# A feed-forward's gate and up products by seven block products for eight, on one Trainium2 core

## The chip, the core and the metric

The kernel runs on one core of a Trainium2 chip. The metric is the device time of one execution in microseconds (us); lower is better. A run of a kernel gives one such time, and a profiled execution gives a trace besides.

## What is computed

One layer of a hybrid decoder block for 512 tokens of width 2048, in float32. A vector `c` is turned into six modulation vectors (shift, scale and gate of the two halves). The first half is a token mixer with three head groups (pooling, gated linear attention, sparse attention) and an output projection. The second half, in which most of the change lies, is a SwiGLU feed-forward network of hidden width 5632:

```python
mod = silu(c) @ w_mod + b_mod
sh_a, sc_a, g_a, sh_f, sc_f, g_f = split(mod, 6)
x = x + g_a * (mixer(modulate(rms_norm(x, norm_mix_gain), sh_a, sc_a)) @ w_out)
hf = modulate(rms_norm(x, norm_ffn_gain), sh_f, sc_f)     # h * (1 + scale) + shift
gate_h, up_h = split(hf @ w_ffn_in, 2)                     # 2048 -> 2 x 5632
x = x + g_f * ((silu(gate_h) * up_h) @ w_ffn_out)          # 5632 -> 2048
```

## The kernel before

Everything is kept transposed: 128 features on the partitions, the 512 tokens along the row. Every number that enters a product is split into a high part of the engine's shorter float32 format (fp32r) and the low part that is left, and `passes` (L496) makes three matmuls for one: high by high, low by high, high by low.

**Weights.** They come as *units* of 128x512 (four tiles of 128x128). SyncE (queue SP) loads two at a time, 512 KB, into the eight slots of `raw` (`load_units`, L302), ScalarE copies a unit into one of four slots of `whi` (its high part, L1011), POOL subtracts it for `wlo` (L387), TensorE uses the unit as stationary tiles against 512 columns of tokens: 4 tiles x 3 passes = 12 matmuls (`weight_unit`, L910). Semaphores tie them: `unit_hi`, `unit_ready`, `unit_used`.

**The feed-forward.** Its hidden width is cut into 11 groups of four tiles (512 columns of gate, 512 of up). A group takes 16 units of gate, 16 of up and 16 of down: 48. The first group's gate and up (the *entry*) run while the normalized activations are being made: for each of 16 feature tiles VectorE makes the value (`hf_value`, L1796), ScalarE its high part, VectorE its low part (L1806). Then a loop of ten passes (L988) follows: one gate tile of the next group, 16 down tiles of the group before, and the other seven gate and up tiles. After the loop come the last 16 down tiles. In the loop VectorE has the multiply of gate and up (L1814), the low part of the hidden values (`huL`, L1819) and the addition of each down tile to the residual (`add_down`, L1838).

**The modulation.** The product of `c` and `w_mod` has its weights (24 *quarters* of 512 columns, 8 loads of 512 KB each) stream through four slots of `modw`. VectorE (`mod_step`, L1349, 16 steps of 128x512 for a quarter) or POOL multiplies each row by its `c` and accumulates. TensorE adds up the partitions (`sum_columns`, L621), VectorE adds the bias (`finish_mod`, L1440). Quarters 15 to 21 and half of 22 go on VectorE beside the output projection, 8 steps behind each of its 15 first tiles. The rest of 22 and all of 23 go into the entry. The last two, 22 and 23, are half of `g_f`, which is first needed at the first down tile.

**The compressed keys.** In the input projection VectorE takes the gathered blocks of keys and then of values (`gt`, L1578, 16 operations each). TensorE makes a small two-layer product of each between its projection steps (the counter `n` of its steps runs to some 120), and VectorE normalizes the keys (L1583 to L1591).

The order on each engine is the order in which the program writes its instructions; there is no scheduler.

Of the kernel before, what the change touches and what calls it, by code (L numbers as in the profile page):

```python
# [13 lines left out]
P = 128  # L14
D = 2048
S = 512
T = S // P
KD = D // P
U = 512
# [17 lines left out]
SPLIT = 4  # L37

# [32 lines left out]
def layer_kernel(nc, xt, wstream, mstream, vecs, rows, tabs, cmp_tab, up, pool_w, w1, w2, out):  # L71
    with ExitStack() as ctx:
# [5 lines left out]
        def at(name, shape, dt=F32, offset=None):  # L78
# [112 lines left out]
        hfH = at("hfH", [P, KD, S], F32R, abase)  # L191
        hfL = at("hfL", [P, KD, S], F32R, abase + KD * S * 4)
        x1T = at("x1T", [P, KD, S], F32, pbase)
        uT = at("uT", [P, KD, S], F32, pbase + 4 * KD * S)
        huH = at("huH", [P, 4, S], F32R, pbase + 4 * KD * S)
        huL = at("huL", [P, 4, S], F32R, pbase + 4 * (KD * S + 4 * S))
        x1sq = at("x1sq", [P, 2, S], F32, tab_base)
        diag = at("diag", [P, T, P], F32, tab_base + 4 * 2 * S)
        gsil = at("gsil", [P, 2, S], F32, tab_base + 4 * 3 * S)
        hfull = at("hfull", [P, 2, S], F32, tab_base + 4 * 5 * S)  # L200
# [39 lines left out]
        gate_done, gate_saved, up_saved, h_hi, h_lo, y_done, y_added = (sem(n) for n in (  # L240
            "gate_done", "gate_saved", "up_saved", "h_hi", "h_lo", "y_done", "y_added"))
# [53 lines left out]

        @block.sync
        def _(sp):
# [38 lines left out]
            with sp.Fori(0, 10) as i:  # L336
                for s in range(4):
                    load_units(4 * i + 16 + s, s)
            load_units(56, 0)
            load_units(57, 1)  # L340
# [13 lines left out]
            with sp.Fori(0, 7) as i:  # L354
                for s in range(4):
                    load_units(4 * i + 78 + s, (s + 2) % 4)
                    load_mod(8 * i + 124 + 2 * s, 2 * s % 4)
                    load_mod(8 * i + 125 + 2 * s, (2 * s + 1) % 4)
            for j in range(106, 124):
                load_units(j, j % 4)  # L360
                if j < 108:
                    load_mod(2 * j - 32, (2 * j - 32) % 4)
                    load_mod(2 * j - 31, (2 * j - 31) % 4)
                if 114 <= j < 118:
                    load_mod(2 * j - 44, (2 * j - 44) % 4)
                    load_mod(2 * j - 43, (2 * j - 43) % 4)
            with sp.Fori(0, (UNITS // 2 - 124) // 4) as i:
                for s in range(4):
                    load_units(4 * i + 124 + s, s)
            for j in range(124 + (UNITS // 2 - 124) // 4 * 4, UNITS // 2):  # L370
                load_units(j, j % 4)

# [6 lines left out]
        def _(pool):  # L379
# [103 lines left out]
            low_parts((U_OUT + 4) // 8, UNITS // 8)  # L483
            for u in range(UNITS // 8 * 8, UNITS):
                low_part(u)

# [5 lines left out]
        def _(pe):  # L492
# [250 lines left out]
            def beside(n):  # L743
# [36 lines left out]
                elif n in MOD_SUMS_IN:  # L780
                    if n == MOD_SUMS_IN[0]:
                        pe.wait_ge(c_saved, 1)
                    sum_columns(8 + MOD_SUMS_IN.index(n), 7)
# [173 lines left out]
            def hf_ready(k):  # L957
                return f_ready, k + 1

            for kq in range(4):  # L960
                for p in range(3):
                    for b in range(2):
                        n = 6 * kq + 2 * p + b
                        weight_unit(U_FFN + n, n % 4, 2 * p + b, kq, hfH, hfL, KD, hf_ready)
                        if n in (13, 22):
                            sum_columns({13: 22, 22: 23}[n], 6)
            pe.wait_ge(mod_read, 25)
            for b in range(2):
                for kq in range(4):
                    weight_unit(U_FFN + 24 + 4 * b + kq, kq, 6 + b, kq, hfH, hfL, KD)  # L970

            def gate_tile(u, n, p):
                pe.wait_ge(gate_saved, n - 1)
                for kq in range(4):
                    weight_unit(u + kq, kq, 2 * (p % 2), kq, hfH, hfL, KD)
# [985 lines left out]
```

## Time and profile before

| what | value |
|---|---|
| median of 3 runs | 2517.69 us (2516.99 to 2521.54) |
| profiled execution | 2524.11 us |
| its span | 2522.3 us, mean granted TensorE clock 0.981 |
| TensorE busy | 2453.7 us (97%), 11645 matmuls |
| VectorE busy | 909.6 us (36%) |
| ScalarE busy | 807.6 us (32%) |
| POOL busy | 1227.3 us (49%) |
| first matmul of the feed-forward | at 1050.36 us |
| DMA over the span | 316.03 MB, mean 125 GB/s |

The span is the time that the trace covers; the execution's own time is 1.8 us longer. Busy time is summed over the span, so it says nothing on any one stage. A granted clock of 1.00 is TensorE's higher level, 2.4 GHz. In the rows further down a time ahead of a row is counted from the span's start; "[2.35 <-PE ps L926]" means that the engine stood idle for 2.35 us before and that TensorE's line 926 released it.

### The profile page before, as it was taken

What the parts mean: (1) busy time and instruction counts of PE and PEld (TensorE: products, weight loads), DVE (VectorE), ACT (ScalarE), POOL (GpSimd) and SP (SyncE); (2) the same over time, 40 slices, a digit from 0 to 9 for tenths busy, and PEclk for the clock granted to TensorE, in tenths of its full rate; (3) what the DMA queues carried; (4) which work ended last, traced back from release to release, by engine and by line L of the source; (5) the groups of instructions that cost most, each with busy time, mean ns of one, the idle gap of its engine ahead of it and who ended that gap; (6) DMA issues with size and microseconds to landing.
All of it is one profiled execution on the core that took longest, in us unless ns stands there. A gap on an engine that the chain in (4) does not pass through costs nothing.

```text
span 2522.3 us, 33133 instructions
## 1 busy us (share of the span) xinstructions
PE 2453.7 (97%) x11645; PEld 2017.0 (80%) x11645; DVE 909.6 (36%) x1358; ACT 807.6 (32%) x1528; POOL 1227.3 (49%) x958
## 2 busy tenths in 40 slices
PE   7989999997899999999999999999999999999999
PEld 5867787876899788788888888888888888888887
DVE  5836322376888588762011111111110202020202
ACT  5433232322667322332222222222222222222221
POOL 5843333446588344354444444444444444444443
PEclk7989999998999999999999999999999999999999
DMA  9832232565122577543333232332333332323333
GB/s 361 317 120 67 67 100 70 170 215 187 42 60 68 204 255 251 192 161 98 92 94 97 91 98 93 92 99 91 95 97 91 95 97 91 100 91 93 98 91 117
DMA packets 86227, 316.03 MB, mean 125 GB/s; under 512 B 9584, under 2 KB 10240, under 8 KB 84736
## 3 DMA queue, kind: packets, MB, share of 16 engines
q1 hardware_dynamic: 84240, 303.31, 37.0%
q10 hardware_dynamic: 1904, 11.62, 1.2%
q8 instruction: 52, 0.85, 0.1%
q14 instruction: 31, 0.25, 0.0%
HBM read 310.69 MB, written 4.19 MB: 125 GB/s over the span
## 4 chain that ended last, share of the span: by engine, by line
PE 78%; issue 11%; POOL 5%; DVE 4%; DMA 0%; ACT 0%; POOLq 0%; ACTq 0%; SPq 0%; DVEq 0%
PE ps L496 69%; POOL wlo L387 5%; PE ps L871 2%; PE ps L860 1%; PE ps L827 1%; DVE macc L1349 1%; PE ps L828 1%; PE ps L568 1%; PE ps L589 1%; DVE pacc L1374 1%; POOL pacc L408 1%; PE ps L926 0%; DVE xT L1395 0%; PE ps L621 0%; DVE biasT L1675 0%
## 5 line engine op out<-in xcount | busy, mean ns | idle before, releaser
L387 POOL TENSOR_TENSOR wlo<-raw,whi 128x512 fp32r<-128x512 f32 x696 | 929.4, 1337 | 1142.3 <-ACT whi L1011 892.0
L1011 ACT ACTIVATE whi<-raw 128x512 fp32r<-128x512 f32 x620 | 390.0, 632 | 1222.7 <-PE ps L496 1091.6
L496 PE MATMUL ps<-hfH,whi 128*128 128x512 f32 x1408 | 556.0, 395 | 1.7 <-DVE hfL L1806 1.7
L496 PE MATMUL ps<-hfH,wlo 128*128 128x512 f32 x1408 | 551.8, 392 | 0.0
L496 PE MATMUL ps<-hfL,whi 128*128 128x512 f32 x1408 | 546.8, 388 | 0.0
L496 PEld LDWEIGHTS ps<-hfH,wlo 128*128 128x128 f32 x1408 | 264.3, 188 | 61.8
L496 PEld LDWEIGHTS ps<-hfL,whi 128*128 128x128 f32 x1408 | 264.4, 188 | 58.3
L496 PEld LDWEIGHTS ps<-hfH,whi 128*128 128x128 f32 x1408 | 264.7, 188 | 56.3 <-DVE hfL L1806 2.3
L1838 DVE SCALAR_TENSOR_TENSOR x1T<-ps,modc,x1T 128x512 f32<-128x512 f32 x176 | 132.2, 751 | 454.3 <-PE ps L496 454.3
L1814 DVE TENSOR_TENSOR hfull<-gsil,ps 128x512 f32<-128x512 f32 x44 | 30.2, 687 | 706.4 <-PE ps L496 706.2
L496 PE MATMUL ps<-huH,whi 128*128 128x512 f32 x704 | 279.1, 397 | 0.5 <-DVE huL L1819 0.5
L496 PE MATMUL ps<-huH,wlo 128*128 128x512 f32 x704 | 279.1, 396 | 0.0
L496 PE MATMUL ps<-huL,whi 128*128 128x512 f32 x704 | 279.1, 396 | 0.0
L1349 DVE SCALAR_TENSOR_TENSOR macc<-modw,cact,macc 128x512 f32<-128x512 f32 x195 | 219.2, 1124 | 7.2 <-DMA modw<-in_mstream 0.5
L496 PE MATMUL ps<-whi,hmH 128*128 128x512 f32 x448 | 186.1, 415 | 5.5 <-DVE xs L1568 2.9
L496 PE MATMUL ps<-whi,hmL 128*128 128x512 f32 x448 | 179.5, 401 | 0.0
L496 PE MATMUL ps<-wlo,hmH 128*128 128x512 f32 x448 | 179.1, 400 | 0.0
L1081 ACT ACTIVATE whi<-raw 128x512 fp32r<-128x512 f32 x120 | 75.3, 630 | 265.2 <-PE ps L496 264.6
L496 PEld LDWEIGHTS ps<-huH,whi 128*128 128x128 f32 x704 | 132.6, 188 | 33.2 <-DVE huL L1819 1.0
L496 PEld LDWEIGHTS ps<-huH,wlo 128*128 128x128 f32 x704 | 132.6, 188 | 32.3
L496 PEld LDWEIGHTS ps<-huL,whi 128*128 128x128 f32 x704 | 132.6, 188 | 32.3
L496 PEld LDWEIGHTS ps<-whi,hmH 128*128 128x128 f32 x448 | 85.6, 191 | 29.0 <-issue 4.1
(283 smaller groups left out, 3040.1 us busy)
## 6 DMA issues: line engine op xcount, KB each, us to landing
raw<-in_wstream SPq DMA_DIRECT2D x370, 512.0 KB, 3.6
modw<-in_mstream SPq DMA_DIRECT2D x160, 512.0 KB, 4.9
modx<-in_mstream SPq DMA_DIRECT2D x32, 512.0 KB, 6.1
xT<-in_xt SPq DMA_DIRECT2D x4, 1024.0 KB, 8.2
w1s<-in_w ACTq DMA_DIRECT2D x2, 2048.0 KB, 8.5
x1T<-in_xt ACTq DMA_DIRECT2D x4, 1024.0 KB, 9.5
out_y<-x1T SPq DMA_DIRECT2D x16, 256.0 KB, 2.0
cmpb<-in_cmp_tab ACTq DMA_DIRECT2D x1, 1024.0 KB, 5.0
```

The costliest lines, as they stand in the source:

```text
L387: nc.gpsimd.tensor_tensor(wlo[:, s, :], raw[:, r, :], whi[:, s, :].bitcast(F32), ALU.subtract).then_inc(unit_ready, 1)
L408: ins = TT(pacc2[q % 2][:, :], pacc2[q % 2][:, :], src, ALU.add)
L496: ins = nc.tensor.matmul(acc, lhs, rhs, start=first and n == 0, stop=last and n == 2)
L568: ins = nc.tensor.matmul(quarter_sums(q)[:, 0:1], pre_tile(m)[:, e * U:e * U + P], cact[:, 2 * d + e:2 * d + e + 1], start=d == 0 and e == ...
L589: nc.tensor.matmul(ps[:, 0, :], ones[:, :], xsq[:, k % 2, :], start=k == 0, stop=k == KD - 1).then_inc(sq_summed, 1)
L827: nc.tensor.matmul(ps[:, bank, 0:w], q_, kA[g % 2][:, b, 0:w], start=True, stop=False)
L871: ins = nc.tensor.matmul(ps[:, 5 + t % 2, b * 256 + r * DH:b * 256 + (r + 1) * DH], pT[:, n % 2, c * P:(c + 1) * P], v_b, start=c == 0, st ...
L1011: A(whi[:, k % SPLIT, :], raw[:, k % 8, :], ACT.Copy).then_inc(unit_hi, 1)
L1081: A(whi[:, u % SPLIT, :], raw[:, u % 8, :], ACT.Copy).then_inc(unit_hi, 1)
L1349: ins = V.scalar_tensor_tensor(out=macc[:, :], in0=src, scalar=scal, in1=macc[:, :], op0=ALU.mult, op1=ALU.add)
L1814: V.tensor_tensor(hfull[:, b % 2, :], gsil[:, b % 2, :], ps[:, bank, :], ALU.mult).then_inc(up_saved, 1)
L1838: V.scalar_tensor_tensor(out=x1T[:, d, :], in0=ps[:, 4 + d % 4, :], scalar=modc[:, M_GF + d:M_GF + d + 1], in1=x1T[:, d, :], op0=ALU.mult, ...
```

## The change

**Gate and up.** Two column tiles of a weight (256 columns) and two halves of the contraction make a 2x2 block matrix, and the tokens are halved into 256 and 256. Eight block products of such a matrix by the 2x2 activations become seven (a scheme of Winograd's kind), of sums and differences of blocks:

- The *weights'* four sums are made for each round by VectorE from the raw units (`make_sum`: a11-a21, a21+a22, that less a11, a12 less that), into `fsum`. Of the seven blocks ScalarE makes the high parts (`fhi`), VectorE five of the low parts (`low_block`), and POOL two (blocks 0 and 5). The three buffers are rings of six blocks.
- The *activations'* seven combinations are made once, in the entry, in two halves of the contraction (`hfH[r]`, `hfL[r]`): three are the values themselves, four are differences (`make_combos`, `low_combo`), by VectorE with ScalarE for the high parts.
- TensorE's `wino_round` multiplies one round: 7 blocks x 4 tiles x 3 passes = 84 matmuls of 256 columns, in place of four units' 48 of 512. Two rounds make a *job* (256 gate or up columns); a group has four jobs, eight rounds.
- The products come together in four banks of PSUM. ScalarE copies the first out, VectorE adds the others (`drain`, seven additions of 128x256). The multiply and the hidden low part are now of 128x1024, two a group.

Down tiles stay as they were, except that the first four of the last group are split in two halves. The loop body is: rounds 0 and 1 of the next group, 16 down tiles, rounds 2 to 7. SP loads the same 512 KB pairs, each waiting for the low parts (of POOL or VectorE) that read the slot last.

**The modulation.** Quarters 22 and 23 move to the compressed keys: SP gets 16 loads of 512 KB into `modg`, each behind a unit load (`load_gf`), VectorE takes one quarter behind each half of the `gt` blocks (`add_gf`), and TensorE sums them at its step n = 95 with eight small matmuls, ahead of quarter 8's, and waits there for VectorE to have read them. The output projection's last tile and the entry lose their steps.

```diff
+RING = 6
+        POOL_LOWS, DVE_LOWS = (0, 5), (1, 2, 3, 4, 6)
...
+            for j in range(44, 58):
+                load_units(j, j % 4)
+                if j == 44:
+                    sp.wait_ge(pool_act, 8)
+                    for n in range(4):
+                        load_gf(n)
+                elif j < 57:
+                    load_gf(j - 41)
...
+            def low_block(at, i):
+                pool.wait_ge(blk_hi, at.blocks(i + 1))
+                s = at.ring(i)
+                src = raw[:, at.slot(RAW_OF[i]), :] if i in RAW_OF else fsum[:, s, :]
+                TT(flo[:, s, :], src, fhi[:, s, :].bitcast(F32), ALU.subtract).then_inc(low_pool, 1)
...
                     if n == MOD_SUMS_IN[0]:
                         pe.wait_ge(c_saved, 1)
+                    if n == MOD_SUMS_IN[0]:
+                        pe.wait_ge(gf_used, 16)
...
+                        ins.then_inc(gf_summed, 1)
+                        pe.wait_ge(gf_read, 1)
...
+            def wino_round(at, job, half, slot, entry=False, banks=None):
+                for i in range(7):
+                    s = at.ring(i)
+                    if i in POOL_LOWS:
+                        pe.wait_ge(low_pool, at.lows(POOL_LOWS.index(i) + 1))
+                    else:
+                        pe.wait_ge(low_dve, at.owns(DVE_LOWS.index(i) + 1))
...
+                    for kp in range(4):
...
+                        w = slice(kp * P, (kp + 1) * P)
+                        for n, (wo, xo) in enumerate(((fhi, hfH), (fhi, hfL), (flo, hfH))):
+                            ins = nc.tensor.matmul(acc, wo[:, s, w], xo[half][:, c, kp, :],
...
             with pe.Fori(0, FG - 1) as j:
+                free_slot(4 * j + 3)
+                for x in range(2):
+                    wino_round(Round(x, j), 0, x, 0)
...
-                for n in range(4 * c, 4 * c + (4 if c < KD - 1 else 0)):
+                if c == 14:
+                    finish_mod(21, 6)
+                for n in range(4 * c, 4 * c + (4 if c < 14 else 0)):
...
+            def low_block(at, i):
+                dve.wait_ge(blk_hi, at.blocks(i + 1))
+                if i in (3, 4):
+                    dve.wait_ge(sums_made, at.sums(i))
+                s = at.ring(i)
+                src = raw[:, at.slot(RAW_OF[i]), :] if i in RAW_OF else fsum[:, s, :]
+                V.tensor_tensor(flo[:, s, :], src, fhi[:, s, :].bitcast(F32), ALU.subtract).then_inc(low_dve, 1)
+            def first_sums(at, between=None):
+                low_block(at, 1)
+                make_sum(at, 0)
+                make_sum(at, 1)
+                if between is not None:
+                    hidden_low(*between)
+                low_block(at, 2)
+                make_sum(at, 2)
+                low_block(at, 3)
+            def last_sums(at):
+                make_sum(at, 3)
+                low_block(at, 4)
+                low_block(at, 6)
...
+            all_values(0)
+            make_combos(0)
+            last_sums(Round(0))
+            low_combo(0, 4, T4)
+            V.tensor_copy(spread[:, :], ps[:, 7, :]).then_inc(spread_saved, 1)
+            first_sums(Round(1))
+            last_sums(Round(1))
+            dve.wait_ge(spread_saved, 1)
+            all_values(1)
+            first_sums(Round(2))
+            make_combos(1)
+            low_combo(1, 4, T4)
+            last_sums(Round(2))
```

Three places show how the instructions stand now. The first is VectorE in the loop, at the start of a pass. Before (`x1T` is the residual, `ps` PSUM, `huL`/`huH` the low and high hidden values), its last rows were:

```order
L1838 SCALAR_TENSOR_TENSOR x1T<-ps,modc,x1T 128x512
L1846 REGISTER_ALU
L1813 ISA
L1814 TENSOR_TENSOR hfull<-gsil,ps 128x512
L1819 TENSOR_TENSOR huL<-hfull,huH 128x512
```

Now round 0 of the next group stands there (`raw` the units, `fsum`, `fhi`, `flo` the ring of block sums, high and low parts), with a drain and a multiply behind it:

```order
L2092 TENSOR_TENSOR flo<-raw,fhi 128x512
...
L2074 TENSOR_TENSOR fsum<-raw 128x512
...
L2076 TENSOR_TENSOR fsum<-raw 128x512
...
L2092 TENSOR_TENSOR flo<-fsum,fhi 128x512
...
L2079 TENSOR_TENSOR fsum<-fsum,raw 128x512
...
L2082 TENSOR_TENSOR fsum<-raw,fsum 128x512
...
L2119 TENSOR_TENSOR hfull<-hfull,ps 128x256
...
L2131 TENSOR_TENSOR hfull<-gsil,hfull 128x1024
```

So VectorE, which had two operations for a gate and up tile, gets nine for each round, all of them with both inputs in SBUF, and the drains.

The second place is VectorE in the entry. Before, a value and a low part took turns for each feature tile (`uT` the value, `hfL` its low part), followed by the modulation's steps:

```order
L1796 SCALAR_TENSOR_TENSOR uT<-x1T,acol,ps 128x512 x2
L1806 SCALAR_TENSOR_TENSOR hfL<-uT,modc,hfH 128x512
...
L1349 SCALAR_TENSOR_TENSOR macc<-modw,cact,macc 128x512 x8
L1440 TENSOR_TENSOR modc<-ps,vec 128x4
L1347 TENSOR_SCALAR macc<-modw,cact 128x512
L1349 SCALAR_TENSOR_TENSOR macc<-modw,cact,macc 128x512 x15
```

Now (`hf` the values, `hfT` the combinations before their split):

```order
L2159 SCALAR_TENSOR_TENSOR hf<-x1T,acol,ps 128x512 x4
L2166 SCALAR_TENSOR_TENSOR hfL_157<-hf,modc,hfH_155 128x256
L2170 SCALAR_TENSOR_TENSOR hfL_157<-hf,modc,hfH_155 128x2x256
...
L2183 TENSOR_TENSOR hfT_159<-hf 128x1024
L2186 SCALAR_TENSOR_TENSOR hfT_159<-hf,rstd 128x256 x4
L2195 SCALAR_TENSOR_TENSOR hfT_159<-hf,modc,hfT_159 128x256 x4
L2178 TENSOR_TENSOR hfL_157<-hfT_159,hfH_155 128x1024
...
L2082 TENSOR_TENSOR fsum<-raw,fsum 128x512
L2092 TENSOR_TENSOR flo<-fsum,fhi 128x512 x2
...
L2216 COPY spread<-ps 128x512
```

The combinations stand between the values of the first half and the last sums of round 0, and the second half's values only behind round 1's sums. The modulation's steps are gone.

The third place is VectorE at the compressed keys, where before the keys' normalization (`kcn`) followed the blocks (`gt`) at once:

```order
L1568 COPY xs<-ps 64x511 x4
L1578 TENSOR_SCALAR gt<-xs,vec 128x128 x16
L1583 COPY kcn<-ps 128x64
L1584 TENSOR_TENSOR kcn<-kcn 128x64
L1585 TENSOR_REDUCE ss<-kcn 128x1
```

and where a quarter (`pmod`, from the loaded `modg`) now stands between the two:

```order
L1822 COPY xs<-ps 64x511 x4
L1849 TENSOR_SCALAR gt<-xs,vec 128x128 x16
L1836 TENSOR_SCALAR pmod_117<-modg,cact 128x512
L1838 SCALAR_TENSOR_TENSOR pmod_117<-modg,cact,pmod_117 128x512 x15
L1855 COPY kcn<-ps 128x64
```

So the keys wait until the 16th step of the first quarter is done, and the second quarter stands ahead of quarter 8 in the same way.

## Rows read from the trace of the kernel before

**Rows 1.** The page, part 4: the lines of the chain that ended last.

```profile
PE ps L496 69%; POOL wlo L387 5%; PE ps L871 2%; PE ps L860 1%; PE ps L827 1%; DVE macc L1349 1%; PE ps L828 1%; PE ps L568 1%; PE ps L589 1%; DVE pacc L1374 1%; POOL pacc L408 1%; PE ps L926 0%; DVE xT L1395 0%; PE ps L621 0%; DVE biasT L1675 0%
```

**Rows 2.** The chain of waits in order of time: start us, us, engine, operation, line.

```profile
1331.47 132.89 PE ps L496 x576
...
2396.37 76.94 PE ps L496 x336
2475.94 43.15 PE ps L496 x183
```

**Rows 3.** Windows: gate/up and down of a pass; first group; busy (x) of engines, PEclk, DMA.

```profile
1050.30:1142.80 92.50, 91.44 (x404) 74.45 (x405) 58.47 (x62) 34.31 (x54) 44.06 (x31) 1.00 0.39 131
1331.30:1419.30 88.00, 88.00 (x387) 72.21 (x386) 7.56 (x9) 24.22 (x39) 41.78 (x32) 1.00 0.31 95
1419.30:1464.20 44.90, 44.90 (x194) 36.08 (x193) 11.26 (x15) 10.62 (x17) 20.68 (x16) 1.00 0.30 93
```

**Rows 4.** Timeline of PE in the attention: start us, us, line, operation [idle before].

```profile
639.62 0.26 PE L842 MATMUL ps<-kcB,qs 128*128 128x32 f32 x1
639.73 0.36 PE L827 MATMUL ps<-kA,qs 128*128 128x256 f32 x1
639.93 0.28 PE L828 MATMUL ps<-kB,qs 128*128 128x256 f32 x1
640.05 0.27 PE L860 MATMUL ps<-ident,pbuf 128*128 128x128 f32 x1
```

**Rows 5.** The same timeline of PE later in the attention, 384 columns.

```profile
802.12 0.34 PE L828 MATMUL ps<-kB,qs 128*128 128x384 f32 x1
802.30 0.49 PE L860 MATMUL ps<-ident,pbuf 128*128 128x128 f32 x3
```

**Rows 6.** Groups of VectorE by line and shape: busy us, mean ns | idle before.

```profile
L1349 DVE SCALAR_TENSOR_TENSOR macc<-modw,cact,macc 128x512 f32<-128x512 f32 x195 | 219.2, 1124 | 7.2 <-DMA modw<-in_mstream 0.5
L1838 DVE SCALAR_TENSOR_TENSOR x1T<-ps,modc,x1T 128x512 f32<-128x512 f32 x176 | 132.2, 751 | 454.3 <-PE ps L496 454.3
L1819 DVE TENSOR_TENSOR huL<-hfull,huH 128x512 fp32r<-128x512 f32 x44 | 45.5, 1035 | 33.8 <-ACT huH L1296 33.8
...
L1814 DVE TENSOR_TENSOR hfull<-gsil,ps 128x512 f32<-128x512 f32 x44 | 30.2, 687 | 706.4 <-PE ps L496 706.2 <-DVE modc L1440 0.2
...
L1709 DVE TENSOR_TENSOR oacc<-ps,coef 128x256 f32<-128x256 f32 x48 | 17.4, 418 | 2.0 <-PE ps L851 1.1 <-PE ps L871 0.4
...
L1633 DVE TENSOR_TENSOR nsq<-q_tok 128x1024 f32<-128x1024 f32 x2 | 2.4, 1222 | 0.0
```

**Rows 7.** Timeline of VectorE at the start of the FFN.

```profile
1050.13 0.74 DVE L1796 SCALAR_TENSOR_TENSOR uT<-x1T,acol,ps 128x512 f32<-128x512 f32 x1
1050.79 0.75 DVE L1806 SCALAR_TENSOR_TENSOR hfL<-uT,modc,hfH 128x512 fp32r<-128x512 f32 x1
```

**Rows 8.** Timeline of all engines beside one hidden low part in the loop.

```profile
1609.44 1.30 POOL L387 TENSOR_TENSOR wlo<-raw,whi 128x512 fp32r<-128x512 f32 x1 [1.44 <-ACT whi L1011]
...
1610.29 1.01 DVE L1819 TENSOR_TENSOR huL<-hfull,huH 128x512 fp32r<-128x512 f32 x1 [0.77 <-ACT huH L1296]
```

**Rows 9.** Groups of ScalarE by line and shape.

```profile
L1011 ACT ACTIVATE whi<-raw 128x512 fp32r<-128x512 f32 x620 | 390.0, 632 | 1222.7 <-PE ps L496 1091.6 <-DMA raw<-in_wstream 125.2 <-issue 5.4
```

**Rows 10.** Window of the normalization ahead of the FFN, columns as in rows 3.

```profile
1043.30:1050.30 7.00, 6.29 (x22) 3.90 (x22) 3.46 (x10) 2.86 (x4) 1.50 (x2) 0.76 0.75 300
```

**Rows 11.** Timeline of VectorE at the compressed keys.

```profile
448.62 0.22 DVE L1583 COPY kcn<-ps 128x64 f32<-128x64 f32 x1 [38.16 <-PE ps L764]
...
490.71 1.03 DVE L1347 TENSOR_SCALAR macc<-modw,cact 128x512 f32<-128x512 f32 x1 [29.96 <-DMA modw<-in_mstream]
```

**Rows 12.** Window of the compressed keys, columns as in rows 3.

```profile
404.00:432.00 28.00, 26.36 (x127) 21.80 (x128) 6.07 (x19) 5.40 (x9) 9.12 (x8) 0.94 0.25 74
```

**Rows 13.** DMA queues from 1200 to 2400 us: packets, MB, share.

```profile
q8 instruction: 2, 0.03, 0.0%
```

**Rows 14.** Waits from 370 to 550 us: us in total, times, longest us.

```profile
PEld ps L496 <- issue: 5.2, 7, 2.5
```

More of the change, by code:

```diff
@@ new lines, in free_down, with load_iteration @@
+            def free_down(at, n):
+                sp.wait_ge(low_pool, at.lows(2 * n + 2))
+            for p in range(4, 16):
+                free_round(Round((p - 4) // 2), p % 2)
+                load_next(p)
+            for p in range(4):
+                free_round(Round(6 + p // 2), p % 2)
+                load_next(p, 0)
+            def load_iteration(j, last):
+                for p in range(4, 24 if not last else 20):
+                    if p < 8:
+                        free_round(Round((p - 4) // 2, j), p % 2)
+                    elif p < 16:
+                        free_down(Down(j), p - 8)
+                    else:
+                        free_round(Round(2 + (p - 16) // 2, j), p % 2)
+                    load_next(p, j)
@@ new lines, in _ @@
+            with sp.Fori(0, FG - 2) as j:
+                load_iteration(j, False)
+                for p in range(4):
+                    free_round(Round(6 + p // 2, j), p % 2)
+                    load_next(24 + p, j)
+            load_iteration(FG - 2, False)
+            for p in range(24, 32):
+                if p < 28:
+                    free_round(Round(6 + (p - 24) // 2, FG - 2), p % 2)
+                else:
+                    free_down(Down(FG - 1, last=True), p - 28)
+                load_next(p, FG - 2)
@@ L955, in _ @@
             keep_warm(S)
[L957 to L970, printed above, removed]
@@ new lines, in _, with add_down @@
+            first_sums(Round(6))
+            last_sums(Round(6))
+            drain(0, gsil, 2)
+            first_sums(Round(7))
+            last_sums(Round(7))
+            def add_down(at, g, d):
+                dve.wait_ge(blk_used, at.blocks(d + 1))
+                dve.wait_ge(y_added, 16 * g + (d + 4))
+                bank = d if at.last and d < 4 else 4 + d % 4
+                V.scalar_tensor_tensor(out=x1T[:, d, :], in0=ps[:, bank, :],
+                                       scalar=modc[:, M_GF + d:M_GF + d + 1], in1=x1T[:, d, :],
+                                       op0=ALU.mult, op1=ALU.add).then_inc(y_added, 1)
@@ L1852, in shape_tables @@
+            own.leave(FG - 1)
+            drain(1, hfull[:, 2:4, :], 4 * FG - 1)
+            multiply(2 * FG - 1, 1)
+            hidden_low(2 * FG - 1, 1)
+            for d in range(KD):
+                add_down(Down(FG - 1, last=True), FG - 1, d)
 def shape_tables():
```

575 lines of the change are left out of this document (431 added, 144 removed).

## The prediction

> **What bounds the kernel now.** I read the chain of waits first. In the page's summary of it one line, the three-pass matmul L496, holds 69% of the span [rows 1]. In the chain in order of time, a pass of the feed-forward loop is a single entry of 576 matmuls, with nothing else between one pass and the next; only the last product starts 2.6 us after the end of the pass before it (2396.37 + 76.94 = 2473.31, then 2475.94) [rows 2]. The windows then split a pass: 88.0 us of gate and up, 44.9 us of down, both with TensorE busy throughout and at the full clock, while VectorE works 7.6 and 11.3 us and POOL 41.8 and 20.7 us of them [rows 3]. So the loop is bound by how fast matmuls follow one another: 88.0 / 384 = 0.229 us for 512 columns. Every other engine has room, VectorE most of all. A change pays here by the columns that it takes off TensorE, as long as nobody else becomes late.
>
> **Gate and up in the loop.** 8 rounds of 7 blocks x 4 tiles x 3 passes = 672 matmuls of 256 columns take the place of 384 of 512. What one costs decides the case, and the FFN has none of 256 columns, so I bound it. From below: the 32-column matmuls of the attention follow one another by 0.11 us although they have almost no columns, each with its own 128x128 weights [rows 4]; that is what a weight load costs when nothing covers it. From above: two 256-column matmuls there start 0.20 us apart (L827 to L828) [rows 4]. Between: L828 to the next instruction is 0.12 us [rows 4], and two thirds of the 0.18 us of a 384-column one [rows 5] give 0.12 again, while half of the FFN's 0.229 would be 0.1146. I take 0.1195, nearest the row with the same width. Then 672 x 0.1195 = 80.3 us for 88.0: **-7.7 us a pass, -77 over the ten passes.** One ns more or less moves 7,392 matmuls by 7.4 us. Down products keep their 192 matmuls and 44.9 us.
>
> **Does VectorE keep up?** A round lasts 84 x 0.1195 = 10.04 us on TensorE. Each needs four sums and five low parts on VectorE, 128x512. Their price is the 0.687 us of the multiply of that shape [rows 6], and instructions in a row start 0.66 us apart [rows 7]. Four rounds (a pair of gate and up jobs) hold 36 x 0.69 = 24.8, two drains of seven 128x256 operations (14 x 0.418 = 5.9 [rows 6]) and two 128x1024 ones (2 x 1.222 = 2.4 [rows 6]): 33.1 us against 40.2. That is room, but not much. It shrinks beside POOL: the subtraction huL took 1.01 us, not 0.69, when it was issued 0.85 us into a POOL subtraction of 1.30 us, and finished 0.56 us behind that one's end [rows 8]; the mean of all 44 is 1.035 [rows 6]. POOL now makes two low parts in a round, eight in four, so at worst 8 x 1.17 = 9.4 us more (a POOL subtraction less the 0.13 us by which the waiting instruction may start ahead of its end): 42.5 for 40.2. I do not take the worst, since a POOL subtraction can also be issued in VectorE's free fifth or beside a drain, whose second input lies in PSUM. And in the 44.9 us of the down products VectorE has 16 x 0.751 = 12.0 us of adds [rows 6] and can catch up. I cost these waits at nothing in the loop. ScalarE's copies, 7 x 0.632 = 4.4 us in a round [rows 9], and POOL's 32 x 1.30 = 41.6 us in a pass (48 before) are covered. SP loads the same bytes.
>
> **The entry.** Today the first group starts at 1050.36 and its 92.5 us end at 1142.8 [rows 3]; its values follow one another behind a VectorE that makes a value and a low part in 1.32 us [rows 7]. Now the activations too must be made into seven combinations before a round can end, and VectorE makes them ahead of its own round sums. For the first half: 8 values x 0.66 and 4 x (0.42 + 0.66) of low parts = 9.6 us, combinations 1.22 + 12 x 0.42 + 4 x 1.22 = 11.1, last sums and lows 2.1, so from 1048.6 round 0 is fed at 1071 and ends, two blocks of 1.43 behind it, at 1074 to 1075. Then a copy 0.7, round 1's nine 6.2, the second half 9.6, first sums 4.1, combinations 11.1, last sums 2.1 = 33.8, some waits on ScalarE, and round 2 ends at 1110 to 1112. Five rounds of 10.04 and 2 us of waits follow: 1163 to 1165 where it was 1142.8. **+22 us.** If nothing waited, eight rounds would take 80 us, 12 less than today; that is the bound below.
>
> TensorE idles for about half of the first 60 us. In the idle-broken stretch before the FFN the granted clock was 0.76 [rows 10]. While it waits for VectorE a low clock costs nothing; I add **+3** for matmuls still slow when the data comes.
>
> **The last two modulation quarters.** They leave the last output tiles and the entry (32 steps of 1.12 us [rows 6], off the chain, so no gain) for the compressed keys: 16 loads of 512 KB, each put on SP's queue behind a unit load, and 32 steps of VectorE after each half of the blocks. VectorE is idle there for 38.2 and 30.0 us [rows 11]; 16 steps take 12 us alone (0.75 each, as L1806 [rows 7], the same form) to 18 us (1.12 [rows 6]), so they fit if the loads come. SP waits between unit loads for a free slot, and the stretch moves 74 GB/s [rows 12], where the one before the FFN moved 300 [rows 10]; as many loads again fit. Behind the waiting steps stand the keys' normalization and later the quarter q=8, for which TensorE stops at step 95. I take +0.5 for its eight small sums and the new wait. If the cover were gone, one quarter's 12 to 18 us would come out there once.
>
> **The tail** splits the first four down tiles in halves so that they need less of the last hidden block; of the 2.6 us gap [rows 2] I give back 1.
>
> **Sum:** -77 + 22 + 3 + 0.5 - 1 = -52.5. The profiled execution took 2524.1 us (span 2522.3), 6.4 over the median of 2517.7, so it becomes 2471.6, and the median about **2465 us**.
>
> **The rivals.** (b) *VectorE and POOL become the bound, and the kernel is slower.* Place: the nine VectorE operations of each round. If each paid what huL pays, 9 x 1.035 with a quarter of the drains (1.47) and of the wide operations (0.6) make 11.4 us a round, 0.4 over the 48 x 0.229 = 11.0 us of today: +32 over the loop's 80 rounds, and with the +24.5 of the other terms about 2575. It decides from a VectorE round of 10.7 us on (11.0 less 24.5 / 80). For it: the one row that shows the two engines side by side is long. Against it: POOL is busy for 2.6 of 10 us in a round, so that most of the nine meet no subtraction. The Trainium skill, SBUF — State Buffer, section "Who interferes with whom", states that a VectorE instruction with two SBUF inputs and a GpSimd one that reads SBUF exclude each other for the whole instruction. The wait of huL agrees in kind. By that rule each round's nine, its share of wide ones and POOL's two run one after the other, 6.2 + 0.6 + 2.6 = 9.4 us by the rows' durations, under 10.04 with a margin of 0.6, as long as the drains (1.47) fall beside POOL; behind it they make 10.9, which is this rival's ground. Chance 10%.
>
> (c) *The 256-column matmul does not hide its weight load.* At 0.127 us gate and up cost 85.3 us a pass, -27 over ten, which the entry (+22, and 3 more for its own rounds) and the clock take back: no gain. At the 0.20 of the upper bound the loop loses 10 x 46 = 460 us. For it: L827 to L828. Against: L827's predecessor had other shapes, and L828's follower came after 0.12. Chance of 0.127 or more: 6%, giving 2515 and up.
>
> (d) *The longer loop is fetched anew.* TensorE's body grows from 576 to 864 matmuls, each with a weight load: 1,152 to 1,728 instructions and some hundred waits. Today only 2 instruction packets move from 1200 to 2400 [rows 13], so the body stays where it is. If the new one did not, each of ten jumps back would stall TensorE; the longest such stall in the trace, an issue wait of a weight load, is 2.5 us [rows 14]. 10 x 2.5 = 25: 2490. The Trainium skill, Runtime: NRT & Kernel Launch, section "Instruction fetch mechanics", gives TensorE room for 2048 instructions and says that a jump out of what is held stalls until the target is fetched. By that page some 1,830 fit, barely; no run shown here tells the size. Chance 12%.
>
> (e) *The change does less than it says:* the entry is not 22 but 45 us longer, since each of its combinations waits for ScalarE and back, or the loop loses 2 us in each pass to VectorE: 2485 to 2505. Chance 12%.
>
> **How the numbers follow.** The forecast has 60%, (b) 10, (c) 6, (d) 12, (e) 12. Its own width: the matmul at 0.116 instead of 0.1195 gives -26, at 0.1225 +22; the entry 10 either way. So 2438 below; above, the range goes to 2510 and takes in (d) and (e) and leaves out (b) and (c) with the edges. A measurement of this kernel tells 0.2%, 5 us, from no change. Faster by more: 60 + 12 + 12 less 1 = 0.83; within: the edge of (e) and of (c), 0.04; slower: (b) and the rest of (c), 0.13.
>
> **What would show it.** In the changed profile: gate/up matmuls (L1138) 0.117 to 0.122 us apart, all busy; passes 125 to 126 us apart for 133.1; VectorE some 75 us busy in each; the entry's end near 1164; no instruction packets in the loop; VectorE's idle at the compressed keys filled, and TensorE unbroken there. Wrong if the rounds show TensorE idle behind flo of VectorE (b), if the spacing is near 0.128 or above with no idle (c), if there is a gap of microseconds at each jump back (d), or if the entry ends beyond 1175 (e).

## The result: 14 us faster, where 52 were forecast

The changed kernel took 2503.59 us (median of 4 runs, 2499.72 to 2511.96) against 2517.5 on the same chip: a ratio of 0.9941, 95% interval 0.9925 to 0.9958. The direction is right, but the gain is a quarter of the forecast. The time lies in the range only because the range had been drawn up to 2510 to take in the rivals (d) and (e). The profiled execution took 2511.96 us, 8.4 over its median; the one of before lay 6.4 over its own.

I read the profile after in the order of the one before. The chain's summary on the page has a new name at its head, "issue", time in which the engine waited for nothing that the profile shows:

```profile
issue 43%; PE 30%; POOL 20%; DVE 7%; DMA 1%; ACT 1%; POOLq 0%; ACTq 0%; DVEq 0%; SPq 0%
PE ps L647 15%; POOL flo L616 7%; POOL flo L626 7%; PE ps L1138 6%; POOL wlo L513 5%; PE ps L1030 2%; PE ps L1019 1%; PE ps L986 1%; PE ps L719 1%; PE ps L987 1%; PE ps L740 1%; DVE macc L1603 1%; DVE pacc L1628 1%; DVE biasT L1950 0%; PE ps L1085 0%
```

L647 is the old L496 [rows 1], L1138 the matmul of a round. What "issue" hides, the windows of one pass show (columns as in rows 3): rounds 2 to 7, the place where the loop jumps back, rounds 0 and 1, the down tiles.

```profile
1621.30:1680.80 59.50, 59.50 (x507) 59.44 (x505) 50.20 (x71) 27.48 (x46) 16.86 (x12) 1.00 0.30 100
1680.80:1684.50 3.70, 0.15 (x2) 0.00 (x0) 0.62 (x1) 1.35 (x3) 1.26 (x1) 0.79 0.28 111
1684.50:1706.70 22.20, 22.16 (x168) 22.17 (x169) 14.66 (x21) 8.53 (x14) 8.29 (x6) 0.88 0.28 89
1706.70:1751.00 44.30, 44.30 (x195) 36.17 (x195) 17.53 (x28) 11.83 (x19) 16.74 (x13) 1.00 0.30 99
```

In the first, 504 matmuls in 59.4 us: 0.118 us each, TensorE without a gap, VectorE 50 of 59.5 us busy. So the two things that I feared for the loop, the price of a 256-column matmul and VectorE's room, came out as taken. In the second TensorE does nothing, and nobody else is busy for more than 1.4 of the 3.7 us. TensorE's timeline there (start us, us, line, operation, [idle before]) has the gap between two matmuls of the same kind, and slower ones behind it:

```profile
1680.56 0.28 PE L1138 MATMUL ps<-hfL,fhi 128*128 128x256 f32 x1
1680.67 0.28 PE L1138 MATMUL ps<-hfH,flo 128*128 128x256 f32 x1
1684.54 0.58 PE L1138 MATMUL ps<-hfH,fhi 128*128 128x256 f32 x1 [3.58 <-issue]
1684.91 0.42 PE L1138 MATMUL ps<-hfL,fhi 128*128 128x256 f32 x1
1685.13 0.41 PE L1138 MATMUL ps<-hfH,flo 128*128 128x256 f32 x1
```

Behind the gap the matmuls stand 0.21 us apart for some 20 of them, so that rounds 0 and 1 take 22.2 us for 19.8. The granted clock of these 5 us is 0.50, the lower level of 1.2 GHz:

```profile
1684.50:1689.70 5.20, 5.16 (x24) 5.17 (x25) 2.17 (x4) 0.63 (x1) 0.00 (x0) 0.50 0.01 3
```

It is so at each of the nine jumps back: gaps of 2.7 to 4.1 us between neighbours, nothing anywhere else in the loop. The view of TensorE's waits from 1200 to 2400 us puts five of them down to "issue" and four to POOL:

```profile
PE ps L1138 <- issue: 18.1, 5, 3.8
PE ps L1138 <- POOL flo L616: 11.1, 4, 3.2
```

And the DMA queues, in the same stretch, moved 83 instruction packets of 16 KB where there were 2 [rows 13]:

```profile
q8 instruction: 83, 1.36, 0.5%
```

That is what rival (d) named; the experiments test it. The stages of the two profiled executions, and of the first experiment, add up as follows (stage starts are the first matmul of that kind in the timeline, in us; the forecast's terms sorted the same way):

| stage | before, us | forecast | changed kernel | passes written out |
|---|---|---|---|---|
| start to the last sum of the norm | 1043.3 | +0.5 | +3.5 | -2.7 |
| from there to the first down tile | 109.7 | +34 | +32.4 | +31.5 |
| first down tile to those of the last group | 1320.1 | -88 | -50.3 | -90.2 |
| to the end | 49.2 | -1 | +2.2 | -0.1 |
| span | 2522.3 | -54.5 | -12.1 | -61.5 |

(The second stage holds a gate tile before and two rounds now, which is why 9 us of the loop's gain stand against it in the forecast: -77 and +22 become -88 and +31, with 3 for the clock. The 2 us over the forecast's -52.5 come from passes that start 133.1 us apart, where 88.0 and 44.9 make 132.9.)

### The profile page after: what moved, and what is told of

Read it like the earlier page. It is cut to its first block, busy times and chain, and to the rows that moved or that the text cites. A ratio compares the mean times of both kernels' runs of the same rounds, so it can differ in the third digit from the quotient of the medians.

```text
span 2510.2 us, 41370 instructions
## 1 busy us (share of the span) xinstructions
PE 2389.8 (95%) x14813; PEld 2130.7 (85%) x14813; DVE 1621.4 (65%) x2449; ACT 973.6 (39%) x1804; POOL 1014.4 (40%) x782
## 4 chain that ended last, share of the span: by engine, by line
issue 43%; PE 30%; POOL 20%; DVE 7%; DMA 1%; ACT 1%; POOLq 0%; ACTq 0%; DVEq 0%; SPq 0%
PE ps L647 15%; POOL flo L616 7%; POOL flo L626 7%; PE ps L1138 6%; POOL wlo L513 5%; PE ps L1030 2%; PE ps L1019 1%; PE ps L986 1%; PE ps L719 1%; PE ps L987 1%; PE ps L740 1%; DVE macc L1603 1%; DVE pacc L1628 1%; DVE biasT L1950 0%; PE ps L1085 0%
## 5 line engine op out<-in xcount | busy, mean ns | idle before, releaser
L1138 PE MATMUL ps<-hfH,fhi 128*128 128x256 f32 x2464 | 709.6, 288 | 52.9 <-POOL flo L616 18.2
L1138 PE MATMUL ps<-hfH,flo 128*128 128x256 f32 x2464 | 706.1, 287 | 0.0
L1138 PE MATMUL ps<-hfL,fhi 128*128 128x256 f32 x2464 | 702.4, 285 | 0.0
L616 POOL TENSOR_TENSOR flo<-raw,fhi 128x512 fp32r<-128x512 f32 x176 | 244.7, 1390 | 812.4 <-ACT fhi L1486 811.7
L1138 PEld LDWEIGHTS ps<-hfH,fhi 128*128 128x128 f32 x2464 | 476.5, 193 | 58.1 <-issue 32.1
L1138 PEld LDWEIGHTS ps<-hfL,fhi 128*128 128x128 f32 x2464 | 480.0, 195 | 0.0
L1138 PEld LDWEIGHTS ps<-hfH,flo 128*128 128x128 f32 x2464 | 473.9, 192 | 0.0
L2092 DVE TENSOR_TENSOR flo<-fsum,fhi 128x512 fp32r<-128x512 f32 x352 | 321.7, 927 | 10.1
L626 POOL TENSOR_TENSOR flo<-raw,fhi 128x512 fp32r<-128x512 f32 x176 | 232.1, 1328 | 168.7 <-ACT fhi L1496 168.5
L647 PE MATMUL ps<-huH,fhi 128*128 128x512 f32 x704 | 276.4, 393 | 2.0 <-DVE huL L2135 2.0
L647 PE MATMUL ps<-huH,flo 128*128 128x512 f32 x704 | 277.2, 394 | 0.0
L647 PE MATMUL ps<-huL,fhi 128*128 128x512 f32 x704 | 276.3, 392 | 0.0
L513 POOL TENSOR_TENSOR wlo<-raw,whi 128x512 fp32r<-128x512 f32 x112 | 158.5, 1417 | 250.2 <-ACT whi L1277 250.2
L1496 ACT ACTIVATE fhi<-raw 128x512 fp32r<-128x512 f32 x176 | 110.3, 631 | 264.3 <-PE ps L647 217.1
L520 POOL TENSOR_TENSOR wlo<-raw,whi 128x512 fp32r<-128x512 f32 x100 | 143.3, 1443 | 148.7 <-ACT whi L1207 142.5
L647 PE MATMUL ps<-whi,hmH 128*128 128x512 f32 x448 | 185.5, 414 | 5.5 <-DVE xs L1822 2.9
L647 PE MATMUL ps<-whi,hmL 128*128 128x512 f32 x448 | 178.8, 399 | 0.0
L647 PE MATMUL ps<-wlo,hmH 128*128 128x512 f32 x448 | 178.6, 399 | 0.0
```

Source lines behind the costliest of these rows:

```text
L513: nc.gpsimd.tensor_tensor(wlo[:, s, :], raw[:, r, :], whi[:, s, :].bitcast(F32), ALU.subtract).then_inc(unit_ready, 1)
L520: TT(wlo[:, u % SPLIT, :], raw[:, u % 8, :], whi[:, u % SPLIT, :].bitcast(F32), ALU.subtract).then_inc(unit_ready, 1)
L616: TT(flo[:, s, :], src, fhi[:, s, :].bitcast(F32), ALU.subtract).then_inc(low_pool, 1)
L626: TT(flo[:, s, :], raw[:, at.slot(d), :], fhi[:, s, :].bitcast(F32), ALU.subtract).then_inc(low_pool, 1)
L647: ins = nc.tensor.matmul(acc, lhs, rhs, start=first and n == 0, stop=last and n == 2)
L1138: ins = nc.tensor.matmul(acc, wo[:, s, w], xo[half][:, c, kp, :], start=half == 0 and side == 0 and kp == 0 and n == 0, stop=half == 1 and ...
```

## The experiments

For the gaps there are two theories at the start. **A**: TensorE's own instructions are fetched anew at each jump back. **B**: another engine, POOL or VectorE, is late at the boundary of a pass. Other runs ask for the price of the moved modulation quarters, of the exclusion between VectorE and POOL, and of the entry.

### No loop on TensorE

```diff
-            with pe.Fori(0, FG - 1) as j:
+            for j in range(FG - 1):
```

> TensorE's ten passes are written out one after the other, with no loop; the other four engines keep theirs. Theory A (TensorE's own instructions are fetched anew at each jump back, since its body of some 1,830 is not held whole): the nine gaps of 2.4 to 3.8 us at the start of round 0 vanish, and with them the slow matmuls behind them, about 5.6 us each, 51 us in all: median near 2453 (2445 to 2460). Theory B (another engine, POOL's first low part or VectorE, is late at the boundary of a pass): the gaps stay and the time is that of the change, 2500 to 2507.

Measured: 2465.94 us for 2519.45 of before, ratio 0.979 (0.9777 to 0.9804). No gap is left between 1106 and 2417 us, and a pass takes 125.0 us (the windows hold rounds 2 to 7, then 0 and 1, then the down tiles):

```profile
1601.10:1661.70 60.60, 60.60 (x508) 60.60 (x507) 49.38 (x71) 27.92 (x46) 16.49 (x12) 1.00 0.30 104
1661.70:1681.80 20.10, 20.10 (x170) 20.10 (x169) 15.33 (x22) 9.26 (x16) 9.21 (x7) 1.00 0.25 84
1681.80:1726.10 44.30, 44.30 (x195) 36.16 (x194) 17.53 (x28) 11.86 (x19) 17.27 (x14) 1.00 0.32 106
```

The four other engines still jump back each pass, so B falls, and the four "POOL" labels were wrong: POOL's low part merely ended near the moment at which TensorE's instructions came. The instructions still have to be fetched (65 packets from 1200 to 2400), but in a row, ahead of need. The saving is 38 us by the medians (2503.59 and 2465.94), not 51. Gap and slow restart do cost some 5.6 us a jump in the changed kernel's trace, but its other matmuls of the rounds start 0.1185 us apart in the mean, those of the straight version 0.120, and that takes 1.1 us a pass back: 4.4 are left. Why they differ by 1% is not shown.

### The changed kernel again, and the kernel before without a loop

> The changed kernel unaltered, beside the next three on the same chip: 2500 to 2508, with nine gaps at the jumps back as in its first profile, and 13 to 17 us under the kernel before.

> The kernel before with TensorE's ten passes written out. Theory A' (the gap belongs to a body that is not held, jumped back to behind 256-column matmuls): the kernel before has no gap to lose, so 2519 within 2. If straight code is faster in itself, by whatever a turn of a loop costs, 2490 or less.

The changed kernel: 2506.29 us for 2519.7, ratio 0.9929 (0.9905 to 0.9953). In this profile all nine waits of TensorE in the loop are "issue":

```profile
PE ps L1138 <- issue: 32.3, 9, 3.9
```

The kernel before with its passes written out: 2522.2, ratio 1.0004 (0.9993 to 1.0015). Straight code is worth nothing by itself; it is worth 38 us to the changed kernel.

### A body that is short enough

The down tiles in the loop lose one of three passes (the hidden low part is left out), which takes 64 matmuls with their weight loads out of the body.

```diff
+                    if short:
+                        nc.tensor.matmul(ps[:, bank, :], fhi[:, s, col], huH[:, k, :], start=k == 0, stop=False)
+                        ins = nc.tensor.matmul(ps[:, bank, :], flo[:, s, col], huH[:, k, :], start=False, stop=k == 3)
+                        continue
```

> The changed kernel without the product of the hidden values' low part in the loop's down tiles (left out: 64 matmuls of 512 columns a pass): TensorE's body falls from some 1,830 to 1,700 instructions. The work left out is 64 x 0.229 = 14.7 us a pass, 147 in ten: 2357. Theory A with a limit between the two sizes: the gaps vanish too, 51 us more, near 2305. Theory A with a limit under 1,700, or theory B: the gaps stay, near 2357.

One run: 2325.7 us, 140 under the straight version; the left-out work is 147. The gaps are gone although the loop stands, the pass takes 110.3 us with TensorE busy throughout, and from 1200 to 2300 us hardly anything is fetched:

```profile
1523.00:1633.30 110.30, 110.30 (x804) 104.93 (x803) 82.27 (x120) 48.85 (x80) 42.97 (x33) 1.00 0.35 115
```

```profile
q8 instruction: 6, 0.10, 0.0%
```

So the size decides whether the body is fetched anew: 1,228 (before) and 1,702 instructions stay, 1,830 don't, as the traces count TensorE's instructions of a pass (matmuls, weight loads and some hundred register operations). My number near 2305 missed by 20. Some 11 to 13 of them are the jumps, which I had priced at 51 us for 38 to 40; for the rest the one profile shows an early stretch 4 us longer than that of the changed kernel (the norm's last sum at 1050.9 us for 1046.9), and with one run no more can be said.

### A long body in the kernel before

```diff
-            with pe.Fori(0, FG - 1) as j:
+            with pe.Fori(0, (FG - 1) // 2) as pair:
+                for h in range(2):
+                    j = 2 * pair + h
...
```

> The kernel before, with two passes written out in each turn of TensorE's loop: five turns of some 2,500 instructions for ten of 1,250. Nothing else changes. Theory A: a gap appears at each of the four jumps back, 3 to 6 us with the slow restart: 2530 to 2540, and instruction packets in the loop. Theory B: no gap, 2517.5 within 2.

This is where the simple form of A fails. With turns of 2,500 instructions the body is fetched anew (53 packets from 1200 to 2400 us), yet there is no gap, every pass takes the 133.1 us of before, and the time is 2519.13, ratio 0.9997 (0.9986 to 1.0009):

```profile
q8 instruction: 53, 0.87, 0.3%
```

```profile
1328.20:1461.30 133.10, 133.10 (x580) 108.49 (x579) 18.81 (x24) 34.85 (x56) 62.34 (x49) 1.00 0.32 96
```

Two explanations were left. **A'**: the fetch takes a time, and the matmuls already handed out to TensorE cover it; with 512 columns each lasts twice as long. **A''**: the gap belongs to a body just over what is held.

### A body far too long, and a jump behind other matmuls

The changed kernel with two passes in a turn (the same edit), and with its loop turned so that the jump comes behind the down tiles:

```diff
+            first_part(0)
+            with pe.Fori(0, FG - 2) as j:
+                second_part(j)
+                first_part(j + 1)
+            second_part(FG - 2)
```

> The changed kernel with two passes written out in each turn of TensorE's loop: five turns of some 3,660 instructions, the jump still behind round 7. Theory A' (the jump's target has to be fetched, and only the matmuls already handed out cover that: 0.118 us each here, 0.229 in the kernel before, where no gap showed with the doubled loop): four gaps of 2.4 to 3.9 us with a slow restart, some 5 us each, 20 over the straight version: 2486 (2480 to 2492). Theory A'' (a gap comes only where the body is just over what is held, not far over it): no gap, 2466.

> The changed kernel with TensorE's loop turned: rounds 0 and 1 and the down tiles of the first pass ahead of it, and each turn begins with rounds 2 to 7 and ends with the next pass's down tiles. The body is as long as before (1,830), but the jump stands behind 512-column matmuls. Theory A': these cover the fetch, no gap, as the straight version: 2466 (2460 to 2472). Theory A'': the gaps stay, 2500 to 2507.

Two passes: 2479.64 for 2523.31, ratio 0.983 (0.9814 to 0.9845). The four jumps each have their gap, 2.8 to 3.7 us, so a body far too long does not escape: A'' falls. One of them:

```profile
1667.59 0.28 PE L1138 MATMUL ps<-hfH,flo 128*128 128x256 f32 x1
1670.71 0.38 PE L1138 MATMUL ps<-hfH,fhi 128*128 128x256 f32 x1 [2.84 <-POOL flo L616]
```

A jump costs less here than the 5 us expected, 12 us in four in the loop's stage (1242.3 us, where the straight version has 1230.0), so the time lies just under the expected range.

The loop turned: 2475.63, ratio 0.9811 (0.9797 to 0.9825), better than the change by a good 1% but not as good as straight code. Its timeline shows why (eight more matmuls like the second stand in the place of the dots):

```profile
1353.29 0.38 PE L1177 MATMUL ps<-ones,ident 128*128 128x128 f32 x2
1353.43 0.36 PE L1138 MATMUL ps<-hfH,fhi 128*128 128x256 f32 x1
...
1354.57 0.28 PE L1138 MATMUL ps<-hfH,fhi 128*128 128x256 f32 x1
1356.22 0.38 PE L1138 MATMUL ps<-hfL,fhi 128*128 128x256 f32 x1 [1.36 <-issue]
1356.44 0.28 PE L1138 MATMUL ps<-hfH,flo 128*128 128x256 f32 x1
```

The gap is 1.5 to 1.9 us between neighbours for 2.7 to 4.1, it comes some ten matmuls behind the jump, and the clock stays up (granted 1.00 from 1354.5 to 1362 us). By A', the 512-column matmuls in front cover a part of the fetch, and the short ones behind the jump run dry before the rest has come. So A' holds in kind, but its "no gap", and with it the expected 2460 to 2472, was too much. That the cover is what differs between this and the kernel before is argued from these three loops; how much is handed out ahead was not measured, and a rival is untested: the loops may also differ in where the jump's target lies within the 16 KB packets that are fetched.

### The moved modulation quarters alone

The kernel before with `load_gf`, `add_gf`, the eight sums at n = 95, and without the steps at the two old places; nothing else.

> The kernel before with the two modulation quarters moved to the compressed keys and nothing else changed. Theory A: the 2.2 us that TensorE loses at its step 95 (eight small sums and the wait for VectorE to read them) is all there is: 2519.7 (2518 to 2521). Rival: the delay grows through the attention as in the changed kernel's profile, to 3.5 to 4 at its end: 2521 to 2523. Other rival: the entry and the last output tiles gain from the steps that they lose: below 2517.

2524.63 for 2519.45, ratio 1.0015 (1.0006 to 1.0024): 1.5 to 6 us slower, more than either theory gave. In its timeline, as in the changed kernel's, quarter 8's sums start 2.2 us behind the gf sums; the columns are those of the timeline above:

```profile
512.62 1.84 PE L796 MATMUL ps<-ones,pmod 128*128 128x1 f32 x16
514.79 1.05 PE L631 MATMUL ps<-ones,macc 128*128 128x1 f32 x8 [0.33 <-DVE modc L1630]
```

The rest of the 5 us I can't place: the last sum of the norm came between 1038.8 and 1050.9 us in the profiles of these kernels, also where nothing was changed ahead of it, so one profile does not settle 3 us. The move itself hides as forecast, and gains nothing in all; from the norm's last sum to the first down tile, where its old steps are gone, the profile has 107.6 us for 109.7. In the changed kernel VectorE takes the first quarter right behind the blocks and still stands idle for 21 of the 38 us [rows 11] before the keys come:

```profile
411.01 16.59 DVE L1838 SCALAR_TENSOR_TENSOR pmod<-modg,cact,pmod 128x512 f32<-128x512 f32 x15
448.79 0.23 DVE L1855 COPY kcn<-ps 128x64 f32<-128x64 f32 x1 [21.19 <-PE ps L915]
```

### How the low parts are shared out

On the straight version, all seven on VectorE, and four of seven on POOL:

```diff
-        POOL_LOWS, DVE_LOWS = (0, 5), (1, 2, 3, 4, 6)
+        POOL_LOWS, DVE_LOWS = (), (0, 1, 2, 3, 4, 5, 6)
...
+        POOL_LOWS, DVE_LOWS = (0, 2, 4, 5), (1, 3, 6)
```

> The straight version (TensorE's passes written out) with all seven low parts of a round on VectorE and none on POOL. Theory L (a subtraction of POOL and one of VectorE with both inputs in SBUF exclude each other): VectorE has 11 x 0.69 + 1.47 + 0.6 = 9.7 us for a round of 9.9 with no partner to wait for: TensorE stays dense in the loop or nearly, and the entry grows by the two more low parts of its first rounds, 3 to 6 us: 2466 to 2480. Theory N (no exclusion, VectorE's room is what its own durations leave): the same number, so this run shows only how near VectorE is to the end of its room.

> The straight version with four low parts of a round on POOL (blocks 0, 2, 4, 5) and three on VectorE. Theory L: one behind the other, VectorE's seven take 4.8, its wide ones 0.6 and POOL's four 5.3, 10.7 us for a round of 9.9, with drains beside: TensorE waits 0.5 to 1 us in each of the loop's 80 rounds, 2505 to 2545. Theory N: VectorE 6.9 and POOL 5.3 us for a round of 9.9, both with ample room: 2466 or a little less.

None on POOL: 2484.11 for 2523.31, ratio 0.9845 (0.983 to 0.986), behind the two-and-five split by 14 us in the ratios and 18 in the times. TensorE now waits for VectorE in the loop, three times a pass (L1135 and L2089 are the round's matmul and VectorE's low part in this kernel):

```profile
PE ps L1135 <- DVE flo L2089: 22.2, 27, 1.5
```

So VectorE was near its end with seven, as 9.7 of 9.9 us had said, but "dense or nearly" was too much: the loop's stage takes 20 us more than the straight version's (1250.1 for 1230.0), the entry 3.6 less and not 3 to 6 more, and the time lies 4 over the expected range. Four on POOL: 2464.28, ratio 0.9747 (0.9717 to 0.9777), and the view of TensorE's waits is empty between 1200 and 2400 us. Its passes take 124.3 us for the straight version's 125.0; the times alone, 2464.28 and 2465.94, do not tell the two apart. Theory L's number was wrong, but not the exclusion, which stands in the timelines of VectorE and POOL (the rows of the two engines, in turn):

```profile
1644.58 1.78 DVE L2094 TENSOR_TENSOR flo<-raw,fhi 128x512 fp32r<-128x512 f32 x1
1646.29 1.78 DVE L2076 TENSOR_TENSOR fsum<-raw 128x512 f32<-128x512 f32 x1
1647.98 0.68 DVE L2078 TENSOR_TENSOR fsum<-raw 128x512 f32<-128x512 f32 x1
```

```profile
1644.06 3.45 POOL L618 TENSOR_TENSOR flo<-raw,fhi 128x512 fp32r<-128x512 f32 x2
```

Two POOL subtractions from 1644.06 on took 3.45 us, and two operations of VectorE beside them 1.78 each for 0.69: they took turns, since 2 x 1.30 + 2 x 0.69 = 3.98 and the last of the four ended 4.01 us after the first began. The Trainium skill, SBUF — State Buffer, section "Who interferes with whom", says that a VectorE instruction with two SBUF inputs contends with a GpSimd one that reads SBUF, and that the lock between them is exclusive; the rows agree. What I had priced wrongly was the turn: one behind the other, VectorE's operations start 0.61 us apart, not 0.69 (1642.05 behind 1641.44), and the drains, which read PSUM, run beside POOL (one at 1653.53 took 0.41 us there, beside two subtractions from 1653.02 on). 7 x 0.61 + 0.6 + 4 x 1.27 = 10.0 us for a round of 9.9 is, as an estimate, just enough.

### The entry

On the straight version the low parts of the activations' four differences are left out; POOL writes zeros in their place.

```diff
-                V.tensor_tensor(hfL[r][:, c, :, :], hfT[r][:, c, :, :], hfH[r][:, c, :, :].bitcast(F32),
-                                ALU.subtract).then_inc(t_low, 1)
...
+                nc.gpsimd.memset(hfL[r][:, c, :, :].bitcast(F32), 0.0).then_inc(t_low, 1)
```

> The straight version with the low parts of the activations' four differences left out (POOL writes zeros in place of VectorE's eight subtractions of 128x1024, 8 x 1.22 = 9.8 us). If VectorE's row of operations sets the length of the entry: 8 to 11 us less, 2455 to 2458. If it is ScalarE's part and the way back and forth, or TensorE: 0 to 3 us less.

2466.7, ratio 0.9779 (0.9762 to 0.9796): no change from the straight version's 0.979. But the run does not answer, since it put a new wait in the place of the old work: TensorE waited for POOL's zeros in both halves (L1148 is the round's matmul, L631 the zeros).

```profile
PE ps L1148 <- POOL hfL L631: 11.1, 2, 6.6
```

That VectorE's row sets the entry is therefore read from the straight version's own window of it, not shown by taking work away: VectorE is busy for 59.4 of 60.8 us while TensorE has 37.

```profile
1046.00:1106.80 60.80, 37.03 (x223) 33.66 (x222) 59.42 (x90) 27.98 (x41) 9.95 (x6) 0.77 0.09 35
```

### The best version

Straight code, four low parts on POOL, and the eight gf sums at n = 94:

```diff
+                elif n == MOD_SUMS_IN[0] - 1:
+                    pe.wait_ge(c_saved, 1)
+                    pe.wait_ge(gf_used, 16)
...
```

> The straight version with four low parts of a round on POOL and TensorE's eight sums of the moved modulation quarters one step earlier (n = 94), so that VectorE has read them when quarter 8's sums come at n = 95. If the 1.4 us that TensorE stood there between the two are all that the earlier place saves, 1 to 2 us under the run with four on POOL: 2460 to 2464, some 42 us under the changed kernel.

2464.11 for 2519.7, ratio 0.9765 (0.975 to 0.978), 42 us under the changed kernel on the same chip (2506.29). In its timeline quarter 8's sums no longer wait; 1.4 us is too little for the times to show.

## Why the prediction was wrong, step by step

- **"What bounds the kernel now"** was right: TensorE's matmuls one behind the other. It is still so between two jumps.
- **The 256-column matmul, 0.1195 us**: right. 672 take 80.7 us in the straight version's pass (1601.1 to 1681.8), 0.120 each, and 80.3 was forecast; in the changed kernel's dense rounds it is 0.118 to 0.119. With 44.3 for the down tiles a pass is 125.0, where the sum had 125.2. Rival (c) falls.
- **VectorE keeps up**: right. It is busy for 83 of 129.7 us of a pass, not 75, since some of its operations meet POOL (the low parts of L2092 from fsum: 0.93 us, mean of 352), but no matmul of the loop waited for it. Rival (b) falls; with all seven low parts on VectorE it shows, at 2 to 3 us a pass.
- **The entry, +22** and **+3** for the clock: right. From the norm's last sum to the first down tile 32.4 us more, 34 forecast. What the low clock took of them no run shows by itself. Rival (e), an entry 45 us longer or a loop that waits for VectorE, falls, though the measured time lies within its 2485 to 2505.
- **The modulation quarters, +0.5**: too small. Cover and queue were right; the eight small sums and the wait behind them cost 2.2 us in the profiles, and the move by itself 1.5 to 6 us.
- **The tail, -1**: wrong, by a misreading. The 2.6 us between two entries of the chain [rows 2] were VectorE's and ScalarE's work on the last hidden block; TensorE had down tiles to do meanwhile and stood idle for 0.54 us of them. In the changed kernel the same wait is 1.95 us, and the stage took 2.2 us more; in the straight version 0.1 less:

```profile
2475.94 0.50 PE L496 MATMUL ps<-huH,whi 128*128 128x512 f32 x1 [0.54 <-DVE huL L1819]
```

```profile
2466.44 0.51 PE L647 MATMUL ps<-huH,fhi 128*128 128x512 f32 x1 [1.95 <-DVE huL L2135]
```

- **The step that failed** is what the sum left out: it took every turn of the loop for as long as its matmuls. Rival (d) named the mechanism, priced it at 2.5 us a jump, 25 in all (for ten jumps; there are nine), and got 12% because 1,830 instructions seemed to fit. They do not. A jump costs 4.4 us here, (90.2 - 50.3) / 9, gap and slow restart included, 40 us in nine of them by the profiles and 38 by the medians. Without them the forecast of -52.5 stands beside -53.5 measured (2465.94 for 2519.45): its terms for the loop and the entry were sound, and the likeliest case was the wrong one. That the two agree to 1 us is partly luck, since the stretch ahead of the norm varies by more from profile to profile.

What should have raised the chance of (d)? The price came from a stall in a stretch of 512-column matmuls (it was the longest from 370 to 550 us, not of the trace), and I did not ask what covers such a stall; the same change that lengthened the body halved the length of the matmuls around its jump. And a body only 11% under a stated size should not have been called fitting on the word of that size.

## What to carry to other kernels

Before a loop body on TensorE is lengthened, count its instructions, two for each matmul, and look at the instruction packets in the loop's stretch: none means that the body is held. A body that is not held can pay at each jump: in these loops it paid most where short matmuls stood on both sides of the jump, and nothing where long ones did. Writing the passes out was worth 38 us here, and with the body 7% shorter the gaps were gone as well. A wait labelled with an engine that had long been done, or "issue", is tested by taking the loop away from one engine and leaving it to the others.

## What the runs showed of the hardware that was not expected

- **How long a body may be.** Bodies of 1,228 and 1,702 instructions were not fetched anew, one of 1,830 was, with 9 packets of 16 KB a pass (83 in 9.2 passes). The Trainium skill, Runtime: NRT & Kernel Launch, section "Instruction fetch mechanics", gives TensorE room for 2048; the runs put what a loop can use of it between 1,702 and 1,830. That a jump out of what is held stalls agrees for the short matmuls, and not for the kernel before with the long loop, which was fetched anew and did not stall.
- **A body fetched anew left gaps of 2.7 to 4.2 us, of 1.5 to 1.9, or none:** with 256-column matmuls on both sides of the jump, with 512 in front and 256 behind, with 512 on both sides. That this is the reason is argued, not shown.
- **An early stretch varies by luck of timing.** Four operations of the attention's bias on VectorE (L1950, the old L1675) took 8.5 us beside POOL in the changed kernel's profile and 3.6 in the straight version's, with the same program ahead of them. A few us in one profile are not a term.
